# The last chunk's share of a norm from prepared products, idle products between TensorE's sums, and stores of 6, 6 and 4 chunks

## The chip, the cores and the metric

The kernel runs on all 8 NeuronCores of one Trainium2 chip. Every core runs the same program on its own 64 of the 512 tokens; nothing is exchanged between cores. The metric is the device time in microseconds of the slowest core, taken as the median of several executions.

## The reference

One residual layer with a convolution mixer, followed by a squared-ReLU MLP and a final RMSNorm, all in float32. What the change touches is the end:

```
mod = cs @ ada_w + ada_b              # cs = silu(c), D = 2048; six vectors of D
sh1, sc1, g1, sh2, sc2, g2 = split(mod, 6)
...
x = x + g2 * sq_relu_mlp(h, w1, w2)
out = x * rsqrt(mean(x * x) + eps) * final_g
```

`g2`, the gate of the second residual, is one scalar for each of the 2048 features. A feature lies on one of 128 partitions of one of 16 chunks (`KC = 16`), and a chunk is a 128 x 64 tile (features x tokens).

## The kernel before

All weights go past once, as one stream of 2 MB units from HBM through SyncE's queue into a ring of seven slots (`raw`). The last units hold the rows of `ada_w` for `g2`, one row block for each chunk. VectorE multiplies such a block by `cs` and sums it along the row (`tail_product`, a fused multiply with an accumulator, L624), which gives the chunk's gate but for its bias. The blocks of the last chunks are split by columns (`SPLITS`, `FINE`), so that less is left to multiply when the last bytes have landed. The last chunk, `LAST = 15`, comes in four pieces of 1024, 512, 256 and 256 columns.

The tail then goes chunk by chunk, over four engines:

1. VectorE: the product of the chunk (L624), written to `mod`.
2. ScalarE: adds the bias, or the earlier half, into `modb` (L582, L586, L589; the last chunk L599).
3. VectorE: `gated`, x1 = y2 * gate + x1 for the chunk (L774); y2 lies in PSUM.
4. ScalarE: `x2_squares` squares x1 into a slice of `relu` (L565), and writes `normed` = x1 * final_g (L566).
5. TensorE: `x2_sum` multiplies the squares by a matrix of ones, so that each of 128 partitions gets their sum over the features, and accumulates the 16 chunks in PSUM bank `FIN_BANK` (all of TensorE's products have L258, that of the helper `mm`).

After chunk 15 ScalarE takes the root (L605), VectorE the reciprocal (L802) and then scales `normed` in three pieces, of 4, 6 and 6 chunks (L806). SyncE issues one store for each piece as it is ready (L251), and the kernel waits for all three at its end. For chunk 15, VectorE does `gated` twice: once with the gate of the first three pieces, from `modb`, and once with the accumulated product of the last piece, straight from `mod`.

Each engine works through its own queue in the order of the code, and waits on semaphores. `x2_sq` tells TensorE of squares, `x2_summed` tells ScalarE of sums, `ada_used` counts VectorE's products, `out_ready` its scaled pieces. `ones` is a 128 x 128 tile of ones; `cs` is 128 x 2048.

Of the kernel before, what the change touches and what calls it, by code (L numbers as in the profile page):

```python
# [22 lines left out]
ALU = mybir.AluOpType  # L23
ACT = mybir.ActivationFunctionType

P = 128
CORES = 8
D = 2048
# [4 lines left out]
T = SEQ // CORES  # L33
HALO = TAPS - 1
TH = T + HALO
KC = D // P
N = 512
NB = D // N
# [7 lines left out]
HC = N // P  # L46
# [6 lines left out]
def dealt(rows):  # L53

    return rows.rearrange("(d c) n -> c d n", c=GROUPS)
# [33 lines left out]


TAIL_UNITS = KC // ADA_PER_UNIT
STORES = ((0, 4), (4, 10), (10, KC))
WHOLE, HALVES = ((0, D),), ((0, D // 2), (D // 2, D // 2))
FINE = ((0, D // 2), (D // 2, D // 4), (3 * D // 4, D // 8), (7 * D // 8, D // 8))
SPLITS = {k: WHOLE if k < KC - 4 else HALVES if k < KC - 1 else FINE for k in range(KC)}


# [2 lines left out]
TAIL_AT = {(k, i): t for t, (k, i, *_) in enumerate(TAIL)}  # L100
SECOND = {k: 6 * KC + n for n, k in enumerate(k for k in SPLITS if SPLITS[k] == HALVES)}
LAST = KC - 1
LAST_COLS = [G2 + LAST] + [6 * KC + len(SECOND) + i for i in range(len(FINE) - 1)]
NMOD = LAST_COLS[-1] + 1

# [14 lines left out]
def trunk_kernel(nc, x, c, par, stream, out):  # L120
    with ExitStack() as ctx:
        def sb(name, shape, dt=F32, scope=ctx):
            return scope.enter_context(nc.sbuf_tensor(name, shape, dt, align_bytes=64))

        def sem(name):
            return ctx.enter_context(nc.semaphore(name))
# [15 lines left out]
        cs = sb("cs", [P, D])  # L142
        pr = sb("pr", [P, NPAR])
        mod = sb("mod", [P, NMOD])
        modb = sb("modb", [P, NMOD])
        b1p = sb("b1p", [P, KC])
        g1b = sb("g1b", [P, KC])
        x1 = sb("x1", [P, KC, T])
        normed = sb("normed", [P, KC, T])
# [3 lines left out]
        square = sb("square", [P, 2, HC * T])  # L153
# [5 lines left out]
        ones = sb("ones", [P, P])  # L159
        ident = sb("ident", [P, P])  # L160
        fold = sb("fold", [P, T])
        eps = sb("eps", [P, 1])
        dump = sb("dump", [P, 1])
        ps = ctx.enter_context(nc.psum_tensor("ps", [P, 8, N], F32))


        IN_BANK, TURN_BANK, LN_BANK, X_BANK = (0, 1), (2, 3), 4, 5
        Y_TURN, X1_BANK = (5, 6), 7
        UP_BANK, HID_TURN, FIN_TURN, FIN_BANK = (4, 5), (6, 7), (6, 7, 4, 5), 0

        def col(name, k=0, n=1):
            return pr[:, COL[name] + k:COL[name] + k + n]
# [12 lines left out]
        c_in, x_in, par_in, out_done = sem("c_in"), sem("x_in"), sem("par_in"), sem("out_done")  # L185
# [19 lines left out]
        y2_copied, y2_turned, x2_done = sem("y2_copied"), sem("y2_turned"), sem("x2_done")  # L205
        x2_sq, x2_summed, x2_gained = sem("x2_sq"), sem("x2_summed"), sem("x2_gained")
        gate2_ready, first_half = sem("gate2_ready"), sem("first_half")
        out_ready, rstd_ready = sem("out_ready"), sem("rstd_ready")
        last_sum = sem("last_sum")


        def slot(unit):
# [18 lines left out]
        def square_of(k):  # L231

            return relu[:].rearrange("p b (k t) -> p (b k) t", t=T)[:, k % (2 * HC), :]

        unit_at = {what: n for n, what in enumerate(UNITS)}
        block = ctx.enter_context(nc.Block())

        @block.sync
        def _(sp):
            for unit in range(NU):  # L240
                if unit >= SLOTS:
                    wait_used(sp, unit - SLOTS)
                if unit < NU - TAIL_UNITS:
                    sp.dma_start(slot(unit), dealt(stream[unit])).then_inc(raw_in[unit % SLOTS], 16)
                for i, (_, _, of, at, _, n) in enumerate(TAIL):
                    if of == unit:
                        sp.dma_start(slot(unit)[:, at:at + n], dealt(stream[unit][:, at:at + n])
                                     ).then_inc(tail_in[i], 16)
            for i, (a, b) in enumerate(STORES):
                sp.wait_ge(out_ready, i + 1)  # L250
                sp.dma_start(dealt(out[:, a * T:b * T]), normed[:, a:b, :].rearrange("p k t -> p (k t)")  # L251
                             ).then_inc(out_done, 16)
            sp.wait_ge(out_done, 16 * len(STORES))

        @block.tensor
        def _(pe):
# [14 lines left out]
            for n in range(NB):  # L271
                last = mm(ps[:, n, :], ones[0:1, :], crow[0:1, n * N:(n + 1) * N], True, True)
# [3 lines left out]
            for k in range(KC):  # L276
                last = mm(ps[:, X_BANK, 0:TH], ones[:], conv[:].rearrange("p k t -> p (k t)")[:, k * TH:(k + 1) * TH],
                          k == 0, k == KC - 1)
# [18 lines left out]
            for b in range(IN_BLOCKS):  # L297
                if b >= 2:
                    pe.wait_ge(rows_ready, b - 1)
                for k in range(KC):  # L300
# [3 lines left out]
                    if b == 0:  # L304
                        pe.wait_ge(h_ready, k + 1)
                    last = mm(ps[0:TH, IN_BANK[b % 2], :], h[:, k, :], slot(unit)[:, k % 8 * N:(k % 8 + 1) * N],
                              k == 0, k == KC - 1)
# [24 lines left out]
            for q in range(ROW_UNITS):  # L332
                wait_unit(pe, unit_at["out", q])
                for kk in range(2):
                    k = 2 * q + kk
                    pe.wait_ge(z_ready, k + 1)
                    for n in range(NB):
                        lo = (kk * NB + n) * N
                        last = mm(ps[0:T, n, :], z[:, k, :], slot(unit_at["out", q])[:, lo:lo + N], k == 0)
                last.then_inc(f32_used, 1)  # L340
            pe.wait_ge(z_ready, KC)
            for n in range(NB):
                unit = unit_at["out", ROW_UNITS + n]
                wait_unit(pe, unit)
                for kk in range(8):
                    k = 2 * ROW_UNITS + kk
# [34 lines left out]
            def x2_sum(k):  # L381
                pe.wait_ge(x2_sq, k + 1)
                mm(ps[:, FIN_BANK, 0:T], ones[:], square_of(k), k == 0, k == KC - 1).then_inc(x2_summed, 1)
# [25 lines left out]
            pe.wait_ge(relu_done, HB)  # L409
            for n in range(NB):  # L410
                turn_y2(n)
            for k in range(KC):
                x2_sum(k)

        @block.scalar
        def _(act):
# [144 lines left out]
            def x2_squares(k):  # L561
                act.wait_ge(x2_done, k + 1)
                if k >= 2 * HC:
                    act.wait_ge(x2_summed, k - 2 * HC + 1)
                act.activation(square_of(k), x1[:, k, :], ACT.Square).then_inc(x2_sq, 1)  # L565
                act.activation(normed[:, k, :], x1[:, k, :], ACT.Copy, scale=col("final_g", k)).then_inc(x2_gained, 1)  # L566
# [10 lines left out]

            for k in range(LAST):
                col_k = slice(G2 + k, G2 + k + 1)
                act.wait_ge(ada_used, products_until(k, 0))  # L580
                if k in SECOND:
                    act.activation(modb[:, SECOND[k]:SECOND[k] + 1], mod[:, col_k], ACT.Identity, bias=col("ada_b", G2 + k)  # L582
                                   ).then_inc(first_half, 1)
                    act.wait_ge(ada_used, products_until(k, 1))
                    act.wait_ge(first_half, sum(q in SECOND for q in range(k + 1)))
                    act.activation(modb[:, col_k], mod[:, SECOND[k]:SECOND[k] + 1], ACT.Identity,  # L586
                                   bias=modb[:, SECOND[k]:SECOND[k] + 1]).then_inc(gate2_ready, 1)
                else:
                    act.activation(modb[:, col_k], mod[:, col_k], ACT.Identity, bias=col("ada_b", G2 + k)  # L589
                                   ).then_inc(gate2_ready, 1)  # L590
                if k > 0:
                    x2_squares(k - 1)

            for i in range(len(FINE) - 1):
                act.wait_ge(ada_used, products_until(LAST, i))
# [4 lines left out]
                               bias=before).then_inc(last_sum, 1)  # L600
                if i == 0:
                    x2_squares(LAST - 1)
            x2_squares(LAST)
            act.wait_ge(x2_summed, KC)
            act.activation(root[:, 0:T], ps[:, FIN_BANK, 0:T], ACT.Sqrt, scale=1.0 / D, bias=eps[:]).then_inc(root_ready, 1)  # L605

        @block.vector
        def _(dve):
# [8 lines left out]
            def chain(ins):  # L617
                dve.wait_ge(dv, step(ins))
# [153 lines left out]
            def gated(k, gate):  # L772

                return dve.scalar_tensor_tensor(x1[:, k, :], ps[:, FIN_TURN[k // HC], k % HC * T:(k % HC + 1) * T], gate,  # L774
                                                x1[:, k, :], ALU.mult, ALU.add)

            def gate_chunk(k):
                dve.wait_ge(y2_turned, k // HC + 1)
                dve.wait_ge(gate2_ready, k + 1)
                gated(k, modb[:, G2 + k:G2 + k + 1]).then_inc(x2_done, 1)  # L780

            def tail_product(t, column):
                _, _, unit, at, lo, n = TAIL[t]
                dve.wait_ge(tail_in[t], 16)
                product(column, slot(unit)[:, at:at + n], n, lo)

            for k in range(LAST):
                tail_product(TAIL_AT[k, 0], G2 + k)
                if k > 0:
                    gate_chunk(k - 1)  # L790
                if k in SECOND:
                    tail_product(TAIL_AT[k, 1], SECOND[k])
            for i, column in enumerate(LAST_COLS):
                tail_product(TAIL_AT[LAST, i], column)
                if i == 0:
                    gate_chunk(LAST - 1)
            dve.wait_ge(last_sum, len(FINE) - 1)
            chain(gated(LAST, modb[:, LAST_COLS[-2]:LAST_COLS[-2] + 1]))
            dve.wait_ge(ada_used, G2 + len(TAIL))
            gated(LAST, mod[:, LAST_COLS[-1]:LAST_COLS[-1] + 1]).then_inc(x2_done, 1)  # L800
            dve.wait_ge(root_ready, 4)
            dve.reciprocal(rstd[:, 0:T], root[:, 0:T]).then_inc(rstd_ready, 1)  # L802
            dve.wait_ge(x2_gained, KC)
# [74 lines left out]
```

## Time and profile before

| | |
|---|---|
| Time, median of 3 runs (lowest to highest) | 856.49 us (855.84 to 858.56) |
| Profiled execution: its own time | 855.34 us |
| Span of its slowest core (core 2); of all cores | 853.6 us; 849.6 to 853.6 us |
| DMA, mean over the span | 337 GB/s |
| Chain that ended last | DMA 56%, VectorE 29%, TensorE 8%, ScalarE 5%, issue 2% |
| Busy: TensorE, VectorE, ScalarE | 541.1, 642.9, 326.8 us |

The span runs from the first to the last instruction of a core; the profiled execution's own time is 1.7 us more. The chain shows what each step waited for. While the weights stream, the 16 DMA engines are full; behind the last bytes stand the steps of the tail, one after the other.

### The profile page before, as it was taken

To read this page: it belongs to the slowest core of one execution; us is meant where nothing else is said; L and a number is where in the kernel's file an instruction comes from. 1 tells how busy PE (TensorE), PEld (TensorE's weight loads), DVE (VectorE), ACT (ScalarE), POOL (GpSimd) and SP (SyncE) were. 2 spreads that over 40 slices of the span, in tenths; PEclk is the share of its full clock that TensorE was granted. 3 is DMA by queue.
4 is the path that set the end of the run, shared out by engine and by line. 5 is a ranking of instruction groups with operands and counts; after the bars stand their busy time and mean duration, and the time that the engine had idled before them with its cause. 6 is when DMAs were issued, how large, how long until landed. Compare 5 with 4: busy or idle time off the path is not lost.

```text
span 853.6 us, 5452 instructions; the slowest of 8 cores (849.6 to 853.6 us)
## 1 busy us (share of the span) xinstructions
PE 541.1 (63%) x1800; PEld 308.9 (36%) x1800; DVE 642.9 (75%) x980; ACT 326.8 (38%) x373; POOL 0.7 (0%) x6
## 2 busy tenths in 40 slices
PE   4200068888983454558778888777777787877621
PEld 2100023333331111113456665455554454545411
DVE  0797726898989995445478887777777777777886
ACT  2121100000001400000467776666657666676422
POOL 0000000000000000000000000000000000000000
PEclk9999999999997586679899999999999999999955
DMA  8999999999999999999999999999999999999994
GB/s 271 341 346 349 342 347 344 344 336 334 345 344 345 346 346 346 347 340 348 347 341 338 348 344 347 338 349 347 340 342 343 346 348 333 348 344 346 340 324 147
DMA packets 22366, 287.26 MB, mean 337 GB/s; under 512 B 2497, under 2 KB 3137, under 8 KB 4417
## 3 DMA queue, kind: packets, MB, share of 16 engines
q1 hardware_dynamic: 22032, 285.75, 97.4%
q10 hardware_dynamic: 306, 1.17, 0.5%
q8 instruction: 14, 0.23, 0.1%
q14 instruction: 14, 0.11, 0.0%
HBM read 286.38 MB, written 0.52 MB: 336 GB/s over the span
## 4 chain that ended last, share of the span: by engine, by line
DMA 56%; DVE 29%; PE 8%; ACT 5%; issue 2%; ACTq 0%; DVEq 0%
DMA raw<-stream 53%; DVE wlo L733 11%; DVE raw L624 10%; PE ps L258 8%; DVE conv L671 6%; ACT whi L431 4%; DMA pr<-par 3%; ACT relu L544 0%; DVE h L747 0%; DVE conv L668 0%; DVE u L655 0%; DVE normed L741 0%; ACTq L436 0%; DVE hid L759 0%; DVE x L774 0%
## 5 line engine op out<-in xcount | busy, mean ns | idle before, releaser
L733 DVE TENSOR_TENSOR wlo<-raw,whi 128x2048 fp32r<-128x2048 f32 x128 | 288.2, 2288 | 75.1 <-ACT whi L431 74.8
L431 ACT ACTIVATE whi<-raw 128x2048 fp32r<-128x2048 f32 x128 | 239.0, 1905 | 92.4 <-DMA raw<-stream 87.8
L624 DVE SCALAR_TENSOR_TENSOR raw<-raw,cs 128x2048 f32<-128x2048 f32 (+2 forms) x102 | 216.3, 2162 | 58.0 <-DMA raw<-stream 58.0
L258 PE MATMUL ps<-raw,h 128*94 128x512 f32 x256 | 120.6, 623 | 108.7 <-DMA raw<-stream 108.7
L258 PEld LDWEIGHTS ps<-raw,h 128*94 128x94 f32 x256 | 42.0, 170 | 176.8 <-issue 169.8
L258 PE MATMUL ps<-raw,z 128*64 128x512 f32 x128 | 72.6, 725 | 51.9 <-DMA raw<-stream 45.3
L258 PE MATMUL ps<-wlo,hid 128*128 128x512 f32 x256 | 79.5, 434 | 37.6 <-DVE wlo L733 35.9
L671 DVE SCALAR_TENSOR_TENSOR conv<-u,pr,conv 128x64 f32<-128x64 f32 x480 | 94.7, 277 | 0.0
L258 PE MATMUL ps<-wlo,h 128*128 128x512 f32 x256 | 78.8, 432 | 24.4 <-DVE wlo L733 22.7
L258 PE MATMUL ps<-whi,h 128*128 128x512 f32 x256 | 77.1, 426 | 13.2 <-ACT whi L431 6.7
L258 PE MATMUL ps<-whi,hid 128*128 128x512 f32 x256 | 73.0, 407 | 8.0 <-ACT whi L431 8.0
L258 PEld LDWEIGHTS ps<-wlo,hid 128*128 128x128 f32 x256 | 45.2, 195 | 69.8 <-DVE wlo L733 63.0
L258 PEld LDWEIGHTS ps<-wlo,h 128*128 128x128 f32 x256 | 47.7, 201 | 52.5 <-DVE wlo L733 44.0
L258 PEld LDWEIGHTS ps<-whi,h 128*128 128x128 f32 x256 | 51.3, 205 | 30.4 <-ACT whi L431 12.1
L258 PEld LDWEIGHTS ps<-raw,z 128*64 128x64 f32 x128 | 19.9, 166 | 99.7 <-issue 57.6
L258 PEld LDWEIGHTS ps<-whi,hid 128*128 128x128 f32 x256 | 46.0, 190 | 24.2 <-ACT whi L431 9.5
L509 ACT ACTIVATE rows<-ps 64x512 f32<-64x512 f32 x4 | 2.4, 591 | 114.1 <-PE ps L258 114.1
L469 ACT ACTIVATE rows<-ps 94x512 f32<-94x512 f32 x8 | 4.7, 593 | 85.8 <-PE ps L258 85.8
L456 ACT ACTIVATE modb<-mod,b1p,pr 128x1 f32<-128x1 f32 x16 | 6.2, 386 | 69.8 <-DVE raw L624 69.8
L258 PE MATMUL ps<-relu,ones 128*128 128x64 f32 x32 | 10.7, 437 | 31.1 <-ACT relu L565 31.1
L258 PE MATMUL ps<-conv,ones 128*128 128x94 f32 (+1 forms) x64 | 12.9, 366 | 26.9 <-ACT conv L482 18.2
L476 ACT ACTIVATE gate<-ps,pr 128x94 f32<-128x94 f32 x16 | 4.6, 336 | 53.2 <-PE ps L258 53.2
(77 smaller groups left out, 242.0 us busy)
## 6 DMA issues: line engine op xcount, KB each, us to landing
raw<-stream SPq DMA_DIRECT2D x128, 2048.0 KB, 34.9
raw<-stream SPq DMA_DIRECT2D x12, 1024.0 KB, 33.8
raw<-stream SPq DMA_DIRECT2D x7, 512.0 KB, 30.0
xh<-x ACTq DMA_DIRECT2D x1, 752.0 KB, 15.7
out<-normed SPq DMA_DIRECT2D x2, 192.0 KB, 2.3
raw<-stream SPq DMA_DIRECT2D x1, 256.0 KB, 20.8
raw<-stream SPq DMA_DIRECT2D x2, 128.0 KB, 17.7
pr<-par ACTq DMA_DIRECT2D x1, 167.6 KB
```

Of the source, the lines that this page charges most:

```text
L258: return pe.matmul(to, stationary, moving, start=first, stop=last, skip_group_check=True)
L431: act.activation(whi[:, p % WS, :], slot(unit)[:, lo:lo + PIECE], ACT.Copy).then_inc(whi_done, 1)
L456: act.activation(modb[:, SC1 + k:SC1 + k + 1], mod[:, SC1 + k:SC1 + k + 1], ACT.Identity, scale=col("norm1_g", k), bias=b1p[:, k:k + 1]).t ...
L469: act.activation(in_order(rows[0:TH, b % 2, :]), dealt_columns(ps[0:TH, IN_BANK[b % 2], :]), ACT.Copy).then_inc(rows_ready, 1)
L476: ins = act.activation(gate[:, b % 2, i, :], turned(TURN_BANK[b % 2], 4, TH)[:, 2 + i, :], ACT.Sigmoid, bias=col("b_in", KC + 2 * b + i))
L509: act.activation(in_order(rows[0:T, n % 2, :]), dealt_columns(ps[0:T, n, :]), ACT.Copy).then_inc(y_rows, 1)
L624: dve.scalar_tensor_tensor(source, source, 1.0, cs[:, at:at + n], ALU.mult, ALU.mult, accum_out=mod[:, column:column + 1]).then_inc(ada_us ...
L671: ins = dve.scalar_tensor_tensor(acc, src, tap, acc, ALU.mult, ALU.add)
L733: dve.tensor_tensor(wlo[:, p % WS, :], slot(unit)[:, lo:lo + PIECE], whi[:, p % WS, :].bitcast(F32), ALU.subtract).then_inc(wlo_done, 1)
```

## The change

There are three edits.

First, the sum of squares of chunk 15 is expanded. With x the value before the gate is applied, y the MLP's output and g the gate (one scalar for each partition), (x + g y)^2 = x^2 + g (2xy) + g^2 y^2. The three products x^2, 2xy and y^2 are made around chunk 6 (`PREPARE`), by two squares of ScalarE and one operation of VectorE. The first is summed at once with the stationary `ones`. The other two are summed at the end, where the stationary operand of TensorE is g (then g^2) spread over 128 columns, in place of `ones`. VectorE therefore makes g and g^2 as 128 x 1 tiles (`gate_of_last`). `gated` for chunk 15 is done once, with g, beside TensorE's sums, and ScalarE only has `normed` to write. `FINE` has three pieces (1024, 512, 512 columns) in place of four.

Second, idle products (`WARMERS`): after the sum of each of chunks 8 to 13 TensorE does three products of `ones` with 512 columns of `cs` into a bank that nobody reads, and one after that of chunk 14; 19 in all.

Third, the stores take 6, 6 and 4 chunks, and ScalarE issues the second of them.

In the code `sp` is SyncE, `pe` TensorE, `act` ScalarE and `dve` VectorE.

```
-STORES = ((0, 4), (4, 10), (10, KC))
+STORES = ((0, 6), (6, 12), (12, KC))
-FINE = ((0, D // 2), (D // 2, D // 4), (3 * D // 4, D // 8), (7 * D // 8, D // 8))
+FINE = ((0, D // 2), (D // 2, D // 4), (3 * D // 4, D // 4))
+PREPARE = 6
+WARMERS = {**{k: 3 for k in range(8, LAST - 1)}, LAST - 1: 1}
...
+        last_x, last_y = x1[:, LAST, :], ps[:, FIN_TURN[LAST // HC], LAST % HC * T:(LAST % HC + 1) * T]
+        last_xx, last_yy, last_xy = (square[:, 0, i * T:(i + 1) * T] for i in range(3))
...
-            for i, (a, b) in enumerate(STORES):
+            for i in (0, 2):
                 sp.wait_ge(out_ready, i + 1)
+                store(sp, *STORES[i])
...
-            for k in range(KC):
+            for k in range(LAST):
                 x2_sum(k)
+                if k == PREPARE:
+                    pe.wait_ge(last_square, 1)
+                    mm(ps[:, FIN_BANK, 0:T], ones[:], last_xx)
+                for _ in range(WARMERS.get(k, 0)):
+                    mm(ps[:, WARM_BANK, :], ones[:], cs[:, 0:N], True, True)
+            pe.wait_ge(last_square, 2)
+            pe.wait_ge(last_cross, 1)
+            pe.wait_ge(last_gate, 1)
+            mm(ps[:, FIN_BANK, 0:T], gate_of_last[:, 0:1].broadcast_to([P, P]), last_xy)
+            pe.wait_ge(last_gate, 2)
+            mm(ps[:, FIN_BANK, 0:T], gate_of_last[:, 1:2].broadcast_to([P, P]), last_yy, last=True).then_inc(x2_summed, 1)
...
+                if k == PREPARE:
+                    act.activation(last_xx, last_x, ACT.Square).then_inc(last_square, 1)
+                    act.wait_ge(last_cross, 1)
+                    act.activation(last_yy, last_y, ACT.Square).then_inc(last_square, 1)
...
-            x2_squares(LAST)
+            act.wait_ge(x2_done, KC)
+            act.activation(normed[:, LAST, :], last_x, ACT.Copy, scale=col("final_g", LAST)).then_inc(x2_gained, 1)
             act.wait_ge(x2_summed, KC)
             act.activation(root[:, 0:T], ps[:, FIN_BANK, 0:T], ACT.Sqrt, scale=1.0 / D, bias=eps[:]).then_inc(root_ready, 1)
+            act.wait_ge(out_ready, 2)
+            store(act, *STORES[1])
...
+                if k == LAST - 2:
+                    dve.wait_ge(last_square, 2)
                 if k > 0:
                     gate_chunk(k - 1)
+                if k == PREPARE:
+                    dve.wait_ge(y2_turned, NB)
+                    dve.scalar_tensor_tensor(last_xy, last_y, 2.0, last_x, ALU.mult, ALU.mult).then_inc(last_cross, 1)
...
+            g, g_squared = gate_of_last[:, 0:1], gate_of_last[:, 1:2]
             dve.wait_ge(last_sum, len(FINE) - 1)
-            chain(gated(LAST, modb[:, LAST_COLS[-2]:LAST_COLS[-2] + 1]))
             dve.wait_ge(ada_used, G2 + len(TAIL))
-            gated(LAST, mod[:, LAST_COLS[-1]:LAST_COLS[-1] + 1]).then_inc(x2_done, 1)
+            dve.tensor_tensor(g, mod[:, LAST_COLS[-1]:LAST_COLS[-1] + 1], modb[:, LAST_COLS[-2]:LAST_COLS[-2] + 1], ALU.add
+                              ).then_inc(last_gate, 1)
+            dve.wait_ge(last_gate, 1)
+            dve.tensor_tensor(g_squared, g, g, ALU.mult).then_inc(last_gate, 1)
+            dve.wait_ge(last_square, 1)
+            gated(LAST, g).then_inc(x2_done, 1)
```

On TensorE the last sums stood in a row before, each waiting only for its squares; this is the end of its program before (`fold` turns the MLP's rows, `relu` holds the squares):

```order
L258 MATMUL ps<-fold,hid_rows 128x64 [waits y2_copied]
L258 MATMUL ps<-fold,hid_rows 128x64 x3
L258 MATMUL ps<-fold,hid_rows 128x64 [waits y2_copied]
L258 MATMUL ps<-fold,hid_rows 128x64 x3
L258 MATMUL ps<-relu,ones 128x64 [waits x2_sq] x16
```

This is the same place now, from the sum of chunk 0 on (`square` holds the prepared products, `cs,ones` are the idle ones):

```order
L268 MATMUL ps<-relu,ones 128x64 [waits x2_sq] x7
L268 MATMUL ps<-square,ones 128x64 [waits last_square]
L268 MATMUL ps<-relu,ones 128x64 [waits x2_sq] x2
L268 MATMUL ps<-cs,ones 128x512 x3
L268 MATMUL ps<-relu,ones 128x64 [waits x2_sq]
L268 MATMUL ps<-cs,ones 128x512 x3
...
L268 MATMUL ps<-relu,ones 128x64 [waits x2_sq]
L268 MATMUL ps<-cs,ones 128x512
L268 MATMUL ps<-square,gate_of_last 128x64 [waits last_gate,last_cross,last_square]
L268 MATMUL ps<-square,gate_of_last 128x64 [waits last_gate]
```

So the sum of chunk 12, for example, has three idle products behind it, then stand the sum of chunk 13, three more, the sum of chunk 14, one more, and only then the two sums with the gate.

On VectorE this is the end before, from the last three pieces of chunk 15's product on:

```order
L624 SCALAR_TENSOR_TENSOR raw,mod<-raw,cs 128x512 [waits tail_in19]
L624 SCALAR_TENSOR_TENSOR raw,mod<-raw,cs 128x256 [waits tail_in20]
L624 SCALAR_TENSOR_TENSOR raw,mod<-raw,cs 128x256 [waits tail_in21]
L774 SCALAR_TENSOR_TENSOR x<-ps,modb,x 128x64 [waits last_sum]
L774 SCALAR_TENSOR_TENSOR x<-ps,mod,x 128x64 [waits ada_used,dv]
L802 RECIPROCAL rstd<-root 128x64 [waits root_ready]
```

And this is the same place now:

```order
L652 SCALAR_TENSOR_TENSOR raw,mod<-raw,cs 128x512 [waits tail_in19]
L652 SCALAR_TENSOR_TENSOR raw,mod<-raw,cs 128x512 [waits tail_in20]
L833 TENSOR_TENSOR gate_of_last<-mod,modb 128x1 [waits ada_used,last_sum]
L836 TENSOR_TENSOR gate_of_last<-gate_of_last 128x1 [waits last_gate]
L802 SCALAR_TENSOR_TENSOR x<-ps,gate_of_last,x 128x64 [waits last_square]
L840 RECIPROCAL rstd<-root 128x64 [waits root_ready]
```

Two small operations stand where the first `gated` stood; they release TensorE, and the one `gated` that is left comes after them.

## Rows read from the trace of the kernel before

**Rows 1.** The page: granted clock in 40 equal slices of the span, in tenths.

```profile
PEclk9999999999997586679899999999999999999955
```

**Rows 2.** The view of the cores: span and mean granted clock.

```profile
core 2: 853.6 us, clock 0.901
...
core 7: 852.0 us, clock 0.905
```

**Rows 3.** The chain that ended last, 846 us on: start, us, what.

```profile
846.00 0.30 ACT modb L599
...
846.97 0.27 ACT relu L565
...
847.28 0.70 PE ps L258 x2
...
848.01 0.32 ACT root L605
...
849.01 0.42 DVE normed L806
849.44 0.47 DVEq L121
849.91 0.47 DVE normed L806
```

**Rows 4.** Timeline of VectorE: start, us, engine, line, operation [idle before].

```profile
825.12 2.29 DVE L624 SCALAR_TENSOR_TENSOR raw<-raw,cs 128x2048 f32<-128x2048 f32 x1 [0.53 <-DMA raw<-stream]
```

**Rows 5.** Timeline of VectorE, the last products.

```profile
844.89 0.68 DVE L624 SCALAR_TENSOR_TENSOR raw<-raw,cs 128x512 f32<-128x512 f32 x1
...
845.50 0.42 DVE L624 SCALAR_TENSOR_TENSOR raw<-raw,cs 128x256 f32<-128x256 f32 x1
...
846.19 0.08 DVE L624 DVE_READ_ACCUMULATOR raw<-raw,cs 128x1 f32 x1
```

**Rows 6.** Timeline of TensorE in the tail (x2 records are one product).

```profile
806.18 0.39 PE L258 MATMUL ps<-relu,ones 128*128 128x64 f32 x2
...
827.97 0.69 PE L258 MATMUL ps<-relu,ones 128*128 128x64 f32 x2 [2.34 <-ACT relu L565]
...
841.38 0.69 PE L258 MATMUL ps<-relu,ones 128*128 128x64 f32 x2 [3.24 <-ACT relu L565]
...
847.28 0.69 PE L258 MATMUL ps<-relu,ones 128*128 128x64 f32 x2 [1.27 <-ACT relu L565]
```

**Rows 7.** The chain that ended last at 802 us: twelve products back to back.

```profile
802.58 2.88 PE ps L258 x24
```

**Rows 8.** Timeline of TensorE, four 512-column products, then turns, at 133 us.

```profile
133.15 3.67 PE L258 MATMUL ps<-raw,h 128*94 128x512 f32 x8 [2.49 <-DMA raw<-stream]
136.66 1.03 PE L258 MATMUL ps<-ident,rows 94*128 94x94 f32 x8
```

**Rows 9.** Timeline of TensorE, eight 512-column products after a pause.

```profile
324.50 9.93 PE L258 MATMUL ps<-raw,z 128*64 128x512 f32 x16 [9.81 <-DMA raw<-stream]
...
360.74 8.87 PE L258 MATMUL ps<-raw,z 128*64 128x512 f32 x16 [8.82 <-DMA raw<-stream]
```

**Rows 10.** Stretches: us, PE, PEld, DVE, ACT, POOL busy, granted clock, DMA, GB/s.

```profile
324.50:330.30 5.80, 5.80 (x7) 1.67 (x8) 0.00 (x0) 0.00 (x0) 0.00 (x0) 0.50 0.96 342
330.30:334.40 4.10, 4.10 (x10) 1.10 (x8) 3.79 (x3) 0.00 (x0) 0.00 (x0) 1.00 1.04 356
```

**Rows 11.** Timeline of TensorE, the kernel's first products.

```profile
2.62 7.16 PE L258 MATMUL ps<-crow,ones 1*128 1x512 f32 x8 [2.62 <-DMA crow<-c]
```

**Rows 12.** The view of line 703: a small addition of VectorE.

```profile
L703 DVE TENSOR_TENSOR modb<-mod,pr x1: 165/165/165, 290.6 to 290.6; 128x16 f32<-128x16 f32 x1
```

**Rows 13.** The view of line 251, the stores: issues, and times to landing.

```profile
L251 SPq DMA_DIRECT2D out<-normed x3: 602/602/609, 849.5 to 850.8; - x3
...
DMA to landing us min/median/max: 2.1/2.3/2.4
```

**Rows 14.** The view of line 436: loads that ScalarE issues.

```profile
L436 ACTq DMA_DIRECT2D pr<-par x3: 712/772/942, 2.0 to 3.8; - x3
```

More of the change, by code:

```diff
@@ L163, in trunk_kernel @@
         dump = sb("dump", [P, 1])
+        gate_of_last = sb("gate_of_last", [P, 2])
         ps = ctx.enter_context(nc.psum_tensor("ps", [P, 8, N], F32))
@@ L169, in trunk_kernel @@
         UP_BANK, HID_TURN, FIN_TURN, FIN_BANK = (4, 5), (6, 7), (6, 7, 4, 5), 0
+        WARM_BANK = 1
         def col(name, k=0, n=1):
@@ L209, in trunk_kernel @@
         last_sum = sem("last_sum")
+        last_square, last_cross, last_gate = sem("last_square"), sem("last_cross"), sem("last_gate")
         def slot(unit):
@@ L233, in square_of, with store @@
             return relu[:].rearrange("p b (k t) -> p (b k) t", t=T)[:, k % (2 * HC), :]
+        def store(eng, a, b):
+            eng.dma_start(dealt(out[:, a * T:b * T]), normed[:, a:b, :].rearrange("p k t -> p (k t)")).then_inc(out_done, 16)
+        last_x, last_y = x1[:, LAST, :], ps[:, FIN_TURN[LAST // HC], LAST % HC * T:(LAST % HC + 1) * T]
+        last_xx, last_yy, last_xy = (square[:, 0, i * T:(i + 1) * T] for i in range(3))
         unit_at = {what: n for n, what in enumerate(UNITS)}
@@ L248, in _ @@
                                      ).then_inc(tail_in[i], 16)
-            for i, (a, b) in enumerate(STORES):
+            for i in (0, 2):
                 sp.wait_ge(out_ready, i + 1)
-                sp.dma_start(dealt(out[:, a * T:b * T]), normed[:, a:b, :].rearrange("p k t -> p (k t)")
-                             ).then_inc(out_done, 16)
+                store(sp, *STORES[i])
             sp.wait_ge(out_done, 16 * len(STORES))
```

## The prediction

> **What bounds the kernel now.** The table above says that DMA holds 56% of the chain of waits and that the stream runs at a steady rate; none of the three edits moves a byte of it or a wait of SyncE on it. So I read the tail, where the change is. The view of the cores comes first: core 2 ends last, and the next one 1.6 us earlier [rows 2]. The chain on core 2 shows what follows the last product: ScalarE's last bias step at 846.00, the two `gated`, the square at 846.97, TensorE's sum at 847.28, the root at 848.01, then the reciprocal, and the scaling in three pieces from 849.01 to 849.91 + 0.47 = 850.38 [rows 3]. The view of the stores says that SyncE needs 0.60 us to issue each, that the last is issued at 850.8, and that a store lands 2.1 to 2.4 us after its issue [rows 13]. TensorE is idle for 2.3 to 3.2 us between sums, the granted clock stands at half in the last slices, and a lone sum takes 0.69 us there, where it took 0.39 us just after the MLP [rows 1, 6]. So 1.74 us pass from the end of the last product (846.19 + 0.08) to the root, all of it in single file on the path to the end.
>
> **The change, part by part.** The profiled execution stands at 855.34 us, 1.15 under the median of the runs; I work out a difference on its core 2 and add it to the median.
>
> *Preparation near chunk 6.* VectorE gets one more 128 x 64 operation (0.28 us, as its `gated`), ScalarE two squares, TensorE one sum. VectorE waited 0.53 us for the stream just there [rows 4], and ScalarE and TensorE idle for over 2 us for each chunk [rows 6]. Cost nothing; with that cover gone it would be 0.28 us.
>
> *Stores.* The scaling pieces are 6, 6, 4 in place of 4, 6, 6: the same sum, so the last piece is ready at 850.38 as before. Before, SyncE was still issuing the second store then, and the third began at 850.8 (three issues of 0.60 us from 849.46, each a little after the other, give 850.76). Now the second is ScalarE's, ready at about 850.03, and SyncE is free: its last store begins at about 850.40, 0.36 us earlier. It carries 128 KB in place of 192 KB. Landing times lie between 2.1 and 2.4 us [rows 13], so size is worth 0 to 0.3 us. I take 0.40 us in all, with 0.36 and 0.66 as bounds on this side. The Trainium skill (DMA: Bandwidth & Descriptors, Anatomy of one DMA) has a time of about 2.0 us fixed plus bytes / 436 GB/s, though for the GpSimd path; as an estimate by that page 64 KB less gives 0.15 us, and this part would be 0.51 us. ScalarE takes 0.71 to 0.94 us to issue a load at the start [rows 14]; if its store, from 850.06 on, took that and landed 2.4 us after its start, with 0.34 us more for the slower issue, it would land at 852.8, which is when SyncE's last one lands at the slowest (850.40 + 2.4). I allow 0.15 us for that, so the other bound of this part is 0.2 us.
>
> *Gate path, if TensorE stands free.* Two products of 256 columns become one of 512. The 512 starts at 845.50 and has the pace of the one before it (0.61 us), so its accumulator is read at 846.11 and done at 846.19, 0.08 us earlier [rows 5]. Then 0.04 us of hand-over, the addition of a 128 x 1 tile (nearest row 0.165 us for 128 x 16 [rows 12]), 0.04 us to TensorE: it could start at 846.44. g^2 is ready about 0.2 us later, behind which the second sum waits no longer than behind the first. At full clock a sum follows its predecessor after 2.88 / 12 = 0.24 us [rows 7], and the last needs its 0.39 us [rows 6]: both done at 847.07, root at 847.10. That is 0.91 us earlier than 848.01. At half clock I double the pace: 846.44 + 0.48 + 0.69 + 0.03 = 847.64, 0.37 us earlier. `gated` and `normed` of chunk 15 now lie beside the sums: from about 846.6, 0.28 and 0.33 us, done by 847.3, ahead of the scaling.
>
> *The idle products.* This is the disputed term. An idle product has 512 float32 columns, as those of the convolution's input have. Four of those took 136.66 - 133.15 = 3.51 us at full clock, 0.88 us each [rows 8]. The queue is in order, so what stands between the sum of chunk 12 and the first sum with the gate counts in full: seven idle products and the three sums of chunks 12, 13 and 14, 7 x 0.88 + 3 x 0.24 = 6.88 us. The sum of chunk 12 can't start before its squares are there, at 841.38 [rows 6]. So TensorE comes free at 848.26 at the earliest, where the gate wants it at 846.44: it is 1.8 us late, even warm. The two last sums end at 848.26 + 0.63 = 848.89, the root starts at 848.92, and that is 0.91 us *later* than before. With the stores: 0.91 - 0.40 = +0.5 us.
>
> *The warm-up.* The clock is at half when the first idle product comes, behind the sum at 827.97. Up to 841.38 there are 13.41 us; the work in them at full clock is 12 idle products and 4 sums, 12 x 0.88 + 4 x 0.24 = 11.52 us. So 1.9 us may be lost to the slow clock without a debt. What a cold start costs is seen in the bursts of eight such products after a pause: at full clock 7.04 us, they took between 8.87 and 9.93 us, the shortest and the longest of four [rows 9]. In the longest the granted clock is 0.50 for the first 5.8 us and 1.00 afterwards [rows 10]; TensorE had idled for 9.81 us before, and was busy all the time until it rose. So 1.8 to 2.9 us are lost, the debt at chunk 12 is 0 to 1.0 us, and I take 0.45. Sum: +0.91 + 0.45 - 0.40 = +0.96 us, with +0.2 (smallest debt, largest gain by the stores) and +1.7 (largest debt, 0.2 by the stores) as ends.
>
> **The rivals.**
>
> *TensorE is in time (0.17).* Then both gains stand: -0.91 - 0.40 = -1.3 us, 855.2 us. The point from which it decides: the 6.88 us would have to fit into 846.44 - 841.38 = 5.06 us, an idle product into 0.62 us. For it: the records' ends are modelled, and the moving operand here lies still in SBUF, with no stream into it. Against it: 0.88 us is taken from start to start, not from ends. It would take last sums that can pass the idle products. The Trainium skill (TensorE: Matmul & The Clock Gate, Step-by-step: what each phase is for) says that matmuls stay in program order and only weight loads are pulled ahead; by that rule, which the turns behind the four products at 136.66 bear out here, this rival can't come about that way, and the page speaks against where the idle products stand.
>
> *The clock doesn't rise (0.04).* The very first burst has eight records of four 512-column products with `ones` as the stationary operand, over one partition, and took 7.16 us, 1.79 us each, without getting faster [rows 11]. If the idle products are like these, 19 x 1.79 = 34.0 us, and with seven lone sums of 0.69 us at most, 4.8, TensorE goes from 827.97 to about 866.8; the last two sums end near 868.0 in place of 847.98. That is +20 us, 876 us, slower by over 2%: the case on the other side. Against it: the eight-product bursts over 128 partitions all rose [rows 9, 10], and the idle ones use 128 too. The result is slower by 0.3% once the clock stays at 0.50 for some 8 us after the first idle product (next rival).
>
> *The clock rises late or falls back in between (0.11).* Each us at half clock costs 0.5 us, and beyond 3.8 us of it, all is debt. A rise only after 8 us gives 0.91 + 2.1 - 0.4 = +2.6 us; a fall between chunks is unlikely, since TensorE then has idle products for 2.6 of each 3.0 us and, once in debt, no pause at all. This holds +1.7 to +3.5 us, 858.2 to 860.
>
> *The edit changes nothing that can be seen (0.03):* the debt and the gains cancel to within 0.2 us.
>
> **How the numbers follow.** The forecast (0.65) is the late TensorE: 856.49 + 0.96 = 857.4 us, its own range 856.7 to 858.2. The rival in time lies at 855.2, and what remains to the other side at up to 860. From 855.0 to 858.8 the range holds the forecast, the first and last rivals and part of the third. A difference under 0.3%, 2.57 us, can't be told from no change here: faster means below 853.9 us, which no case reaches but by a stray median (0.03); slower means above 859.1 us, the clock that doesn't rise, the worse half of the late one, and a stray median (0.10); the rest is the same (0.87).
>
> **What would show it.** Right: in the tail of the changed kernel the granted clock is at full from about 834 us on; idle products cost 0.88 us each; TensorE has no idle time from chunk 12 to its last sum; the first sum with the gate starts 1.8 us or more after VectorE's addition; the chain runs through idle products; the last store is issued within 0.05 us of the last scaling. Wrong: TensorE waits for VectorE at the end (then -1.3 us), the clock falls back between idle products, an idle product takes much less than 0.88 us, or ScalarE's store lands last. On another core the debt can be larger; it decides only if by 1.6 us or more, the distance to the second slowest [rows 2].

## The result, and the profile after

| | before | changed |
|---|---|---|
| Time, median | 856.05 us (22 runs, 854.22 to 858.56) | 857.45 us (22 runs, 855.25 to 858.63) |
| Ratio, 95% interval | | 1.0015 (1.0008 to 1.0021) |
| Span of the slowest core in the profile | 853.6 us (core 2) | 856.0 us (core 4) |

The change costs 1.3 us (0.7 to 1.8). That is less than the 0.3% that was set as the bound of "the same", and it is clear of noise. The stream of weights is as before (mean 336 GB/s in place of 337).

The chain of the changed kernel, where [rows 3] had seven steps over four engines, runs on TensorE alone up to the root (start us, us, what):

```profile
842.77 7.94 PE ps L268 x26
...
850.74 0.32 ACT root L631
...
851.09 0.56 DVE rstd L840
...
851.74 0.56 DVE normed L844
...
852.77 0.33 DVE normed L844
```

The chain sums 26 records of TensorE in 7.94 us with no wait in them. What these are, the timeline of TensorE on this core shows (start, us, engine, line, operation; two records are one product):

```profile
829.08 0.69 PE L268 MATMUL ps<-relu,ones 128*128 128x64 f32 x2 [2.98 <-ACT relu L586]
829.56 5.43 PE L268 MATMUL ps<-cs,ones 128*128 128x512 f32 x6
...
840.67 0.33 PE L268 MATMUL ps<-relu,ones 128*128 128x64 f32 x2
840.84 2.79 PE L268 MATMUL ps<-cs,ones 128*128 128x512 f32 x6
843.47 0.33 PE L268 MATMUL ps<-relu,ones 128*128 128x64 f32 x2
843.64 2.79 PE L268 MATMUL ps<-cs,ones 128*128 128x512 f32 x6
846.27 0.33 PE L268 MATMUL ps<-relu,ones 128*128 128x64 f32 x2
846.43 2.79 PE L268 MATMUL ps<-cs,ones 128*128 128x512 f32 x6
849.07 0.33 PE L268 MATMUL ps<-relu,ones 128*128 128x64 f32 x2
849.23 1.08 PE L268 MATMUL ps<-cs,ones 128*128 128x512 f32 x2
850.15 0.56 PE L268 MATMUL ps<-square,gate_of_last 128*128 128x64 f32 x4
```

The first two rows are the sum of chunk 8, which still had to wait for its squares, and the first three idle products. The sums from 840.67 on are those of chunks 11, 12, 13 and 14 and, in the last row, the two with the gate. From 840.67 to 849.07 each sum with its three idle products takes exactly 2.80 us, and no row has a wait: TensorE is the bound. Its inputs had long been there, as the rows of ScalarE and VectorE on the same core say:

```profile
841.54 0.24 ACT L586 ACTIVATE relu<-x 128x64 f32<-128x64 f32 x1
...
846.33 0.08 DVE L652 DVE_READ_ACCUMULATOR raw<-raw,cs 128x1 f32 x1
...
846.52 0.16 DVE L833 TENSOR_TENSOR gate_of_last<-mod,modb 128x1 f32<-128x1 f32 x1
846.71 0.16 DVE L836 TENSOR_TENSOR gate_of_last<-gate_of_last 128x1 f32<-128x1 f32 x1
...
850.74 0.32 ACT L631 ACTIVATE root<-ps,eps 128x64 f32<-128x64 f32 x1 [3.29 <-PE ps L268]
```

The squares of chunk 12 are made at 841.54 and wait 1.7 us for their sum (843.47). The gate is there at 846.68 and waits until 850.15. The idle time noted in the last row, 3.29 us of ScalarE, is that wait. So from the start of the last accumulator read to the root pass 4.41 us, where before it was 1.82 us (846.19 to 848.01, [rows 3, 5]). I call this **the distance to the root**. On the eight cores it was 1.81 to 1.82 us before and is 2.61, 4.41, 2.64, 2.77, 4.41, 4.23, 4.61 and 3.47 us now, 3.64 us in the mean.

The clock does what the idle products are for, late (columns as in [rows 10]):

```profile
829.50:835.40 5.90, 5.90 (x11) 2.80 (x11) 5.20 (x7) 1.38 (x6) 0.00 (x0) 0.50 0.99 317
835.40:850.60 15.20, 15.20 (x46) 7.51 (x45) 9.96 (x25) 4.31 (x17) 0.00 (x0) 1.00 0.35 121
```

TensorE is busy without a pause in both stretches. It is at half clock for the first 5.9 us and at full clock from then until the end. On the eight cores the clock rose between 830 and 835 us, 3.0 to 6.2 us after the sum of chunk 8 began.

### The profile page after: what moved, and what is told of

Read it like the earlier page. It is cut to its first block, busy times and chain, and to the rows that moved or that the text cites. A ratio compares the mean times of both kernels' runs of the same rounds, so it can differ in the third digit from the quotient of the medians.

```text
span 856.0 us, 5534 instructions; the slowest of 8 cores (852.8 to 856.0 us)
## 1 busy us (share of the span) xinstructions
PE 551.6 (64%) x1842; PEld 310.3 (36%) x1842; DVE 643.0 (75%) x980; ACT 327.2 (38%) x373; POOL 0.7 (0%) x6
## 4 chain that ended last, share of the span: by engine, by line
DMA 56%; DVE 28%; PE 9%; ACT 4%; issue 2%; ACTq 0%; SPq 0%; DVEq 0%
DMA raw<-stream 53%; DVE wlo L761 10%; PE ps L268 9%; DVE raw L652 8%; DVE conv L699 7%; ACT whi L452 3%; DMA pr<-par 3%; ACT relu L565 0%; DVE conv L696 0%; DVE u L683 0%; DVE h L775 0%; DVE hid L787 0%; ACTq L457 0%; DVE normed L769 0%; DVE centred L726 0%
## 5 line engine op out<-in xcount | busy, mean ns | idle before, releaser
L268 PE MATMUL ps<-raw,z 128*64 128x512 f32 x128 | 69.5, 698 | 55.6 <-DMA raw<-stream 49.0
L268 PE MATMUL ps<-wlo,h 128*128 128x512 f32 x256 | 77.0, 423 | 25.2 <-DVE wlo L761 22.5
L268 PE MATMUL ps<-whi,h 128*128 128x512 f32 x256 | 73.1, 408 | 11.6 <-DVE h L775 6.8
L268 PEld LDWEIGHTS ps<-wlo,h 128*128 128x128 f32 x256 | 44.8, 192 | 56.0 <-DVE wlo L761 49.2
L268 PEld LDWEIGHTS ps<-whi,h 128*128 128x128 f32 x256 | 48.3, 194 | 27.9 <-ACT whi L452 9.6
L268 PE MATMUL ps<-conv,ones 128*128 128x94 f32 (+1 forms) x64 | 12.7, 363 | 27.7 <-ACT conv L503 18.3
L268 PEld LDWEIGHTS ps<-conv,ones 128*128 128x128 f32 x64 | 12.0, 269 | 32.7 <-ACT conv L503 18.7
```

What stands on the lines that cost most here:

```text
L268: return pe.matmul(to, stationary, moving, start=first, stop=last, skip_group_check=True)
```

## The experiments

All kernels were timed beside the kernel before on the same chip, e1 to e4 on one chip and e5 to e8 on another, e9 and e10 on a third. The distance to the root is taken on all eight cores of one profiled execution of each. A delay of TensorE that it carries from chunk to chunk, because its queue is longer than the time between two chunks, is called a debt below.

| kernel | ratio to before (95%) | distance to the root, us (mean) |
|---|---|---|
| e1_no_idle | 0.9997 (0.9988 to 1.0007) | 1.61 to 1.62 |
| e2_idle_early | 1.0026 (1.0013 to 1.0039) | 2.61 to 4.70 (3.50) |
| e3_idle_short | 1.0005 (0.9996 to 1.0014) | 1.15 to 1.16 on six, 5.76 and 5.82 on two |
| e4_stores_only | 0.9999 (0.9991 to 1.0008) | 1.80 to 1.82 |
| e5_idle_two | 0.9982 (0.9973 to 0.9990) | 1.16 to 1.17 on seven, 1.45 on one |
| e6_idle_only | 1.0018 (1.0009 to 1.0028) | 2.32 to 5.37 (3.89) |
| e7_idle_trim | 0.9989 (0.9981 to 0.9998) | 1.16 to 3.07 (1.98) |
| e8_changed_again | 1.0025 (1.0015 to 1.0035) | 3.04 to 4.70 (3.88) |
| e9_two_again | 0.9980 (0.9971 to 0.9989) | 1.15 to 1.16 |
| e10_no_idle_again | 0.9992 (0.9984 to 1.0001) | 1.61 to 1.62 |

**e1_no_idle, e10_no_idle_again: are the idle products the cost?**

```
-WARMERS = {**{k: 3 for k in range(8, LAST - 1)}, LAST - 1: 1}
+WARMERS = {}
```

> The changed kernel without the 19 idle products; everything else stays. Queue theory: the idle products cost what the prepared products and the stores give, so without them TensorE is free when the gate is ready, but at half clock: root 0.4 us earlier after the last product than before (1.4 us after the last accumulator read in place of 1.8), stores 0.3 us, in all -0.7 us against the kernel before (about 855.4 where before has 856.05) and -2.1 us against the changed one. Rival (the sums with the gate as the stationary operand are slow by themselves, or the extra waits on VectorE are): the changed kernel's distance to the root, 2.6 to 4.6 us, stays above 2.5 us and the time is near 857.

The distance falls to 1.62 us on every core, and the time to that of before or a little under it: -0.3 us (-1.0 to +0.6), where -0.7 was expected. The tail of the slowest core at half clock, from the chain that ended last:

```profile
850.82 0.17 DVE gate_of_last L833
850.99 0.14 issue
851.13 1.10 PE ps L268 x4
...
852.25 0.32 ACT root L631
```

So the loss was that of the idle products, and the sums with the gate are not slow by themselves: 1.10 us for two at half clock. It is 0.14 us from the end of the addition to TensorE's start, where I had put 0.04, and 0.10 us of the 0.2 by which the distance is above the expected 1.4 us. The second timing was laid down with this:

> The changed kernel without idle products once more: root 1.62 us after the last accumulator read, stores 0.3 us, -0.5 us against before (0.9994). Rival (the first timing, 0.9997, was all there is): no gain.

0.9992 is -0.7 us (-1.4 to +0.1). The -0.5 us of the tail fits, and no gain isn't excluded.

**e6_idle_only: do the idle products alone make the loss?** The kernel before, with nothing but this, the line that sets `WARMERS` as in the changed kernel, and the number of the idle bank:

```
...
                 x2_sum(k)
+                for _ in range(WARMERS.get(k, 0)):
+                    mm(ps[:, WARM_BANK, :], ones[:], cs[:, 0:N], True, True)
```

> The kernel before with the 19 idle products of the changed one only (3 behind each of chunks 8 to 13, 1 behind 14), in its own chain with one sum for chunk 15. Queue theory: the seven behind chunk 12 make TensorE late here too; the one sum that is left ends 0.24 us earlier than two would, so the root comes 2.4 us (no debt) to 4.4 us after the last accumulator read, 3.4 us in the mean over the cores, in place of 1.82: +1.6 us against before, +0.2 us against the changed kernel. Rival (the lateness comes from the sums with the gate): 1.6 to 1.8 us and no loss.

They do: 1.0018 is +1.5 us, with the gate out of play. The distance is 3.89 us in the mean, 0.5 us more than expected. TensorE on its slowest core, where the last row is the one sum of chunk 15:

```profile
843.22 0.33 PE L260 MATMUL ps<-relu,ones 128*128 128x64 f32 x2
...
846.02 0.33 PE L260 MATMUL ps<-relu,ones 128*128 128x64 f32 x2
...
848.82 0.33 PE L260 MATMUL ps<-relu,ones 128*128 128x64 f32 x2
...
849.90 0.33 PE L260 MATMUL ps<-relu,ones 128*128 128x64 f32 x2
```

Again 2.80 us from sum to sum. The last accumulator read and the root on that core, from the timeline of VectorE and from the chain:

```profile
845.50 0.08 DVE L628 DVE_READ_ACCUMULATOR raw<-raw,cs 128x1 f32 x1
...
850.27 0.32 ACT root L609
```

That is a distance of 4.77 us, where [rows 3, 5] give 1.82.

**e2_idle_early: is it the warm-up, or the seven products at the end?**

```
-WARMERS = {**{k: 3 for k in range(8, LAST - 1)}, LAST - 1: 1}
+WARMERS = {**{k: 3 for k in range(5, LAST - 1)}, LAST - 1: 1}
```

> The changed kernel with idle products from chunk 5 on in place of 8 (28 of them); the seven behind chunk 12 stay. Queue theory: the loss to the slow clock is paid off before chunk 12, so the root comes 1.82 - 0.91 + 1.63 = 2.5 us after the last accumulator read on every core, none at 3.5 or above as on half of the cores now; time about 0.4 us above before, 0.9 under the changed kernel. Rival (more idle products load the core or the clock and cost in proportion): slower than the changed kernel by half a microsecond or more.

This expectation failed. The clock rose early (at 823 to 826 us on the eight cores), and the distance is still 3.50 us in the mean, in place of 2.5 everywhere. The time is 2.2 us above before. Its slowest core:

```profile
822.09 4.11 PE L268 MATMUL ps<-cs,ones 128*128 128x512 f32 x6
...
829.05 0.33 PE L268 MATMUL ps<-relu,ones 128*128 128x64 f32 x2
...
831.85 0.33 PE L268 MATMUL ps<-relu,ones 128*128 128x64 f32 x2
...
837.45 0.33 PE L268 MATMUL ps<-relu,ones 128*128 128x64 f32 x2
...
841.02 0.43 PE L268 MATMUL ps<-relu,ones 128*128 128x64 f32 x2 [0.61 <-ACT relu L586]
...
843.92 0.33 PE L268 MATMUL ps<-relu,ones 128*128 128x64 f32 x2
```

Once warm, TensorE starts a sum each 2.80 us, chunk after chunk: in these rows once with a wait of 0.61 us for its input and otherwise with none. So it isn't the warm-up alone that makes a debt. Three idle products leave almost nothing of the time that the stream gives to a chunk, so a debt once made is hardly paid off. From chunk 8 to chunk 12 the kernel before took 13.4 us on core 2, the one in [rows 6], but 12.5 us in the mean over its eight cores and 10.4 us on core 4; four chunks of 2.80 us want 11.2. My allowance of 1.9 us was core 2's, whose stream was the latest. The rival of this run (a cost for each idle product by load) asked for 0.5 us more than the changed kernel. By time it isn't settled: e2 is 2.2 us above before, the changed kernel 1.3 us in its first timing and 2.1 us in e8, and no chip has timed the two together. The distance speaks against it: with nine more idle products it is 3.50 us, where the changed kernel has 3.64 and 3.88.

**e7_idle_trim: the seven at the end alone.** Three behind each of chunks 8 to 12, one behind 13, none behind 14:

```
+WARMERS = {**{k: 3 for k in range(8, LAST - 2)}, LAST - 2: 1}
```

> The changed kernel with its idle products from chunk 8 on, three behind each of 8 to 12, but one behind 13 and none behind 14 (16 in all, four behind chunk 12 in place of seven). Queue theory: three idle products less are 2.56 us less in the queue; where the debt at chunk 12 is under 0.9 us the root comes 1.16 us after the last accumulator read, elsewhere up to 2.0 us; mean over the cores 1.3 us, -0.8 us against before. Rival (the debt is made by the warm-up alone and the last seven fit): as the changed kernel, 3.6 us in the mean, +1.3 us.

The distance falls from 3.9 us (e8, same chip) to 1.98 us, and 1.0025 turns into 0.9989. By the medians that is 2.9 us back, from three idle products that want 2.56 us; the distance explains 1.9 us of it, and the rest is within what the two intervals leave open. Some cores are still in debt from the warm-up, more than I had expected: 1.3 us in the mean and 2.0 at the most were expected, and core 3 has 3.07. Both terms are thus real: what stands behind chunk 12, and the debt that TensorE brings to it.

**e3_idle_short: warm early, and four products at the end.**

```
+WARMERS = {**{k: 3 for k in range(5, LAST - 2)}, LAST - 2: 1}
```

> Idle products from chunk 5 on, three each up to chunk 12, one behind chunk 13, none behind 14: four behind chunk 12 in place of seven. Queue theory: 4 x 0.853 + 3 x 0.24 = 4.1 us fit into the 5.06 us up to the gate, TensorE waits for VectorE and is at full clock: root about 0.9 us after the last accumulator read, time -0.91 - 0.35 = -1.25 us against before, about 854.8. Rival (the clock falls in the short pauses): root 1.4 us after it, -0.7 us, as without idle products.

Six cores have 1.16 us, so TensorE was in time there; their granted clock is 1.00 from 829 to 849 us. Cores 6 and 7, of one die, have 5.8 us, and the clock column tells why. Core 6, the stretch from 827 us on:

```profile
827.00:853.00 26.00, 26.00 (x64) 12.42 (x63) 18.87 (x37) 7.07 (x29) 0.00 (x0) 0.81 0.57 192
```

and its timeline of TensorE there:

```profile
841.56 0.38 PE L268 MATMUL ps<-relu,ones 128*128 128x64 f32 x2
...
844.98 0.37 PE L268 MATMUL ps<-relu,ones 128*128 128x64 f32 x2
...
848.40 0.37 PE L268 MATMUL ps<-relu,ones 128*128 128x64 f32 x2
```

The granted clock is 0.81, where the kernel before has 0.50 to 0.52 from 820 us on, on every core. A chunk takes 3.42 us in place of 2.80 (2.80 / 0.81 = 3.46). ScalarE's squares of chunks 8 to 12 took 12.6 us on this core, 3.15 us for a chunk. TensorE was 3.8 us late at the sum of chunk 8 and 4.9 us late at that of chunk 12. The idle products did not bring this level on. They begin at 822.83 us on this core, and its clock was 0.81 over the stretch from 440 to 600 us, too. The page of this run, which is that of core 7, shows the same in its 40 slices of 21.5 us each, where [rows 1] has 9 almost throughout the second half:

```profile
PEclk9999999999996666779878888788888888878767
```

Cores 4 and 5, of the same die, had 0.79 from 440 to 600 us too, but 1.00 from 827 us on, and they were in time. The Trainium skill (TensorE: Matmul & The Clock Gate, Part 1) tells of such a level, 13/16 of full clock, once a third core of a die runs dense matmuls; the row agrees in the level, and no run here shows what brought it on.

By time the expectation failed: -1.25 us was expected, and +0.4 us (-0.3 to +1.2) came. The profiled execution, at 861.82 us, isn't the reason. In the eleven others the mean granted clock of every core is 0.90 to 0.93, and their median is 858.09 us, where before has 857.63. Their distances weren't recorded, so why they gain nothing stays open. A debt from the warm-up, which three idle products for a chunk hardly pay off (e2, e7), would do it, but that isn't shown.

**e5_idle_two, e9_two_again: two idle products for a chunk.** Two behind each of chunks 5 to 12, one behind 13:

```
+WARMERS = {**{k: 2 for k in range(5, LAST - 2)}, LAST - 2: 1}
```

> The changed kernel with two idle products behind each of chunks 5 to 12 and one behind chunk 13, none behind 14 (17 in all, three behind chunk 12). Queue theory: at full clock a chunk takes TensorE 2 x 0.853 + 0.24 = 1.95 us of the 2.9 us that the stream gives it, so a debt is paid off in three chunks, also at a granted clock of 0.81 (2.4 us); behind chunk 12 stand 3.3 us in 5.06 us. Root 1.16 us after the last accumulator read on all eight cores, as where the short version was in time, in place of 1.82: -0.66, with the stores -1.0 us against before. Rival (with pauses of 1 us in each chunk the clock doesn't rise or falls back): root 1.62 us after it, as without idle products, -0.5 us; and with the clock at half throughout the 17 products would make it several microseconds late.

This is the version that beats both kernels: 854.12 us where, on the same chip, before has 855.63 and the changed kernel 857.58 (e8). TensorE on its slowest core in the profile, core 1:

```profile
820.69 3.73 PE L268 MATMUL ps<-cs,ones 128*128 128x512 f32 x4
824.21 0.53 PE L268 MATMUL ps<-relu,ones 128*128 128x64 f32 x2
...
826.95 0.33 PE L268 MATMUL ps<-relu,ones 128*128 128x64 f32 x2
...
829.30 0.43 PE L268 MATMUL ps<-relu,ones 128*128 128x64 f32 x2 [0.24 <-ACT relu L586]
...
837.25 0.43 PE L268 MATMUL ps<-relu,ones 128*128 128x64 f32 x2 [0.46 <-ACT relu L586]
...
845.69 0.91 PE L268 MATMUL ps<-square,gate_of_last 128*128 128x64 f32 x4 [0.70 <-DVE gate_of_last L833]
```

The burst from cold leaves a debt at chunk 6 that is paid by chunk 8, and from 829.30 on each sum waits for ScalarE again, which is what one wants to see. The clock holds through pauses of 0.2 to 1.3 us. On core 0 the chain has

```profile
844.03 0.17 DVE gate_of_last L833
844.20 0.14 issue
844.33 0.64 PE ps L268 x4
```

with 0.64 us for the two sums, against 1.10 us in e1. On core 1 they took 0.91 us, and the clock of that stretch is below full (0.86, the last figure but two in the second row), which is the 1.45 us of that core:

```profile
826.00:843.00 17.00, 14.09 (x39) 5.68 (x37) 15.22 (x25) 4.75 (x21) 0.00 (x0) 1.00 0.83 278
843.80:846.70 2.90, 2.10 (x8) 1.05 (x6) 1.99 (x10) 1.47 (x6) 0.00 (x0) 0.86 0.01 3
```

Run a second time:

> The version with two idle products a chunk once more, beside the one without any: root 1.2 us after the last accumulator read in place of 1.82, stores 0.3 us, -1.0 us against before (0.9989), and 0.4 us under the version without idle products, if the chip stays at full clock. Rival (the -1.5 us of its first timing was more than its tail explains, so something outside the tail gains too): -1.5 us again.

It gave -1.7 us (-2.5 to -0.9). Both intervals hold the -1.0 us of the tail (0.9988), near their upper ends, and both middles lie 0.5 us or more below it. Whether anything outside the tail gains stays open. Against e10 on the same chip it is 0.77 us less by the medians, where the distance gives 0.46; the two intervals overlap.

**e4_stores_only.** The kernel before with `STORES = ((0, 6), (6, 12), (12, KC))` and the second store on ScalarE.

> The kernel before with the stores of the changed one only (6, 6 and 4 chunks, ScalarE issues the second). My term: the last store is issued 0.36 us earlier after the root and lands up to 0.1 us faster, -0.3 to -0.4 us. Rival (ScalarE's store, with its slower issue, lands last and ends the kernel): -0.2 us or nothing.

By time it can't be told from before, nor from what was expected. The view of its stores:

```profile
L236 SPq DMA_DIRECT2D out<-normed x2: 573/591/609, 851.5 to 852.3; - x2
L236 ACTq DMA_DIRECT2D out<-normed x1: 667/667/667, 852.0 to 852.0; - x1
...
DMA to landing us min/median/max: 2.7/3.0/3.1
```

and the end of its chain:

```profile
851.94 0.33 DVE normed L810
```

The last scaling ended at 851.94 + 0.33 = 852.27 and the last store was issued at 852.3, so the issue follows the scaling at once, where before it came 0.4 us after it (850.38 and 850.8). But landing took 2.7 to 3.1 us here, where [rows 13] has 2.1 to 2.4. On the other cores it took 2.1 to 3.0 us before and 2.3 to 3.1 us here. From the root to the end of the span it was 5.45 to 6.14 us on the eight cores before, 5.62 in the mean, and 5.57 here, 5.40 in the changed kernel and 5.27 in e1. The gain is 0.05 to 0.35 us by these means, inside the scatter of landing.

**e8_changed_again.**

> The changed kernel once more, beside the others on one chip: root 2.6 us (no debt) to 4.6 us after the last accumulator read, mean 3.6 us; +1.3 us against before.

1.0025 is +2.1 us (+1.3 to +3.0), a little more than the first time; the intervals meet at 1.0015 to 1.0021. The distance is as before, 3.88 us in the mean.

## Why the prediction was right, and what in it missed

The forecast was +0.96 us and TensorE late; it came to +1.3 us (0.7 to 1.8), and TensorE is late on every core. By its own steps:

- *Preparation near chunk 6*: free, as said. The distance of 1.62 and 1.16 us in e1 and e5 leaves no room for a delay there.
- *Stores*: 0.40 us is more than any of the runs shows (0.05 to 0.35 us). The issue moved as worked out; landing scatters by more than the gain, and the smaller last store did not land sooner (on e4's slowest core 3.1 us for 128 KB, 2.7 and 3.0 us for 192 KB).
- *Gate path*: with TensorE free I had the root at 847.10, 0.99 us after the accumulator read at 846.11. e5 shows 1.16 us, and e1 1.62 us at half clock, where I had 1.53. What was off is the two hand-overs: 0.14 us in place of 0.04 to TensorE, and 0.19 us from the start of the accumulator read to the addition in place of 0.12. The two sums took 0.64 us at full clock for my 0.63.
- *The idle products*: seven of them and three sums were to take 6.88 us behind the sum of chunk 12. They took 850.15 - 843.47 = 6.68 us. An idle product is 0.853 us, not 0.88. e7 shows what three of them are worth.
- *The warm-up*: this is the term that was mis-sized. I took a debt of 0 to 1.0 us at chunk 12, 0.45 as the middle. On core 4 it was 1.7 us: the sum of chunk 8 began at 829.08, the clock rose 6.3 us later and so lost 3.15 us, and 11.2 + 3.15 us of work stood against 12.7 us. Over the eight cores the sum of chunk 12 came 0 to 2.7 us after its squares were there, 1.2 us in the mean. The loss to the slow clock was 1.5 to 3.1 us, 2.5 in the mean, for the 1.8 to 2.9 that I read off [rows 9]. The time to pay it off was wrong: I allowed 1.9 us, read on the one core with the latest stream (13.4 us from chunk 8 to 12), and the eight cores of the changed kernel have 12.55 us in the mean, which leaves 1.35 us. e2 shows the other side of this: even with a warm clock, 2.80 us a chunk leaves nothing to pay with.
- *The rival of the clock that doesn't rise* did not come about: it rose on all eight cores. The profile of e3 shows a relative of it that I had no rival for, a level between the two, on two cores of one execution. There the distance was longest.
- *The rival in time*, -1.3 us, is what the kernel does with fewer idle products: -1.5 and -1.7 us in e5 and e9. Without any it is -0.3 and -0.7 us (e1, e10), and with nothing but the idle products +1.5 us (e6). So it was how many idle products stand in the queue and where, and nothing else in the change, that decided the sign.

The core that ends last changed, from core 2 to core 4. I had asked for 1.6 us more debt for that. The distance on core 4 is 1.8 us longer than on core 2, but that alone did not decide it: core 6 has the longest distance, 4.61 us, and ended 1.9 us before core 4, as its last accumulator read was at 844.01 us, 2.3 us before core 4's.

How near the forecast came is in part luck. The terms as measured are +0.79 us for the late TensorE without a debt (2.61 for 1.82), 1.2 us of debt and 0.2 us from the stores, +1.8 us in all; the distances give +1.6 us (3.64 - 1.82 - 0.22). I had the first term 0.1 us too high, the second 0.75 too low and the third 0.2 too high. The two timings of the change, +1.3 and +2.1 us, lie on either side of that sum, and +0.96 us lies below both.

## What to carry to other kernels

Work that only keeps an engine's clock up stands in that engine's queue like any other, so it has a budget: its time for a period, warm, must stay under the period by enough to pay off the cold start, and what stands behind the last input must fit into the time until the final one is ready. Read that budget on the core with the tightest interval, not on the core that ended last. Here two products in place of three for each chunk, begun earlier, and three in place of seven behind chunk 12 turned +2.1 us into -1.5 us on one chip (e8 and e5). No run tells apart what the smaller number for each chunk and the earlier start did.

## What the runs showed of the hardware that I had not expected

- A granted clock of 0.81 on cores of one die during an execution, from 827 to 853 us on core 6 of e3, with durations longer to match (3.42 us for 2.80). The same core had 0.81 from 440 to 600 us, long before the first idle product.
- The clock stood at 1.00 from 826 to 845 us on core 1 of e5, where TensorE paused for 0.2 to 1.3 us before the sum of each chunk from 829.30 us on.
- A stationary operand that is one column spread over 128 (the gate) loads and multiplies like a full tile: two sums in 0.64 us at full clock, as two with `ones` were estimated from [rows 6, 7].
- On the slowest cores a store of 128 KB landed 2.4 to 2.5 us after its issue in the changed kernel and 3.1 us in e4, and one of 192 KB in 2.1 to 2.4 us before and 2.7 to 3.0 us in e4: size didn't show.
